# Transposing and splitting mixer outputs among the last attention units instead of after them

## The chip, the cores and the metric

The kernel runs on one NeuronCore of a Trainium2 chip. Five engines matter: PE (matrix products; its weight loads are listed apart as PEld), ACT (activations and copies), DVE (elementwise work and reductions), POOL (a little elementwise work early in each layer) and SP, which here only issues transfers from memory. Each engine runs its own list of instructions in the order written; they meet through semaphores. The metric is the device time of one execution in microseconds (us). Before the change it is 1871.74 us, the median of three runs from 1871.17 to 1871.94.

## The reference

A hybrid diffusion backbone of two layers on 256 latent and 256 context tokens of width 1024. Cut to what matters here, a layer `l` is

```python
h = modulate(rmsnorm(x, norm_mix[l]), mod[0], mod[1])
pl = split_columns(h @ w_in[l])                     # one combined input projection
oa = diff_attention(pl[0:3], ...)                   # 4 heads of 128: columns 0..511
ob = latent_attention(pl[3:6], ...)                 # 4 heads of 64:  columns 512..767
og = hgrn2(pl[6:11], ...)                           # recurrence:     columns 768..1023
x = x + mod[2] * (concatenate([oa, ob, og], -1) @ w_out[l])
h = modulate(rmsnorm(x, norm_ffn[l]), mod[3], mod[4])
x = x + mod[5] * (swiglu(h) if l == 0 else moe_swiglu(h))   # dense; then top 2 of 8 experts
```

`diff_attention` ends with an RMSNorm over each head's 128 columns and a gain. In layer 0 context tokens take the same path (four token tiles of 128); in layer 1 only the two latent tiles have outputs.

## The kernel before, in words

All large products are float32 made of three reduced-precision products: each operand is split into a rounded high part and the rest, and PE adds hi*hi, lo*hi and hi*lo. A split therefore costs one ACT copy (`..._hi`) and, after it, one DVE subtraction (`..._lo`). Weights come in slabs of 128x2048, loaded by SP into a ring of three buffers `raw` (L717), split by ACT at L450 into `w_hi` and by DVE at L453 into `w_lo`, rings of three too. The `Splitter` (`up_to`) waits for the slab's load and for its ring place.

The attention of a layer is a pipeline of units, one per token tile and head: 32 in layer 0 (16 differential, then 16 latent), 16 in layer 1 (8 and 8). In step `u` of its loop PE issues `scores(u)` (L1257 differential, L1260 latent), the transposes of the probabilities of unit u-2 (L958 into `acc`), `values(u-3)` (L1282) and some products of the modulation matrix (L970). DVE takes the minimum of the scores (L2407), the reciprocal (L2420) and writes the scaled output of unit u-3 into `pj` (L2400, `finish`, signal `attended`); ACT takes the exponential (L1787) and copies the transposed probabilities (L1797, `probsT`). Spread over the latent units, ACT squares the differential outputs (L1806), DVE sums them (L2441), and DVE scales them by root and gain (L2452, L2453).

After the last unit the three engines meet at a barrier, `phase_end(..., "attn")`. Then comes what is called the tail here. For k = 0..7 (128 columns of the concatenated output each) PE transposes `pj` (L958 into `tmp`), ACT rounds the result into `hT_hi` (L1824), DVE subtracts into `hT_lo` (L2460). Between them ACT and DVE split the first two slabs of `w_out`, and ahead of k = 6 PE makes the rows of the residual gate, `gates(0)` (L1311), which ACT copies out (L1816). PE then waits for the last `hT_lo` and the gate rows, and `project` multiplies by the first half of `w_out` (L892, L896), slab by slab; the second half follows, and the feed-forward part. The lines just named hold in both layers; in layer 0 a k has four transposes, in layer 1 two.

The buffers `daqT` and `dakT` of the differential queries and keys lie where `hT_hi` will be, `mqT` and `mkT` of the latent ones where `hT_lo` will be, so nothing of `hT` could be written while latent units ran.

The barrier and the order of the tail on PE are these lines:

```python
pe.wait_ge(*sig("attended").at((l, len(us) - 1)))
phase_end(pe, "pe", "attn")
for k in range(KD):
    if k == 768 // P:
        gates(0)
    if k >= 4:
        pe.wait_ge(*sig("oT_lo").at((l, k - 4)))
    for t in act_t: ...            # transposes of pj
pe.wait_ge(*sig("oT_lo").at((l, KD - 1)))
```

Of the kernel before, what the change touches and what calls it, by code (L numbers as in the profile page):

```python
# [23 lines left out]
F32 = mybir.dt.float32  # L24
F32R = mybir.dt.float32r
ALU = mybir.AluOpType
# [3 lines left out]
P = 128  # L30
D = 1024
KD = D // P
# [120 lines left out]
def program(nc, dram, out, known, seen):  # L153
# [5 lines left out]
    with ExitStack() as ctx:  # L159
# [92 lines left out]
        dakT = over("dakT", [P, DA_HEADS, TOK], b)  # L252
        mqT = over("mqT", [MLA_QK, MLA_HEADS, TOK], b)
        mkT = over("mkT", [MLA_QK, MLA_HEADS, TOK], b)
        assert b[0] <= PJ
# [4 lines left out]
        k_tok = over("k_tok", [P, 2, MLA_HEADS, MLA_QK], b)  # L260
        cT = over("cT", [P, 2, 3, P], b)
        b = [FREE + 2 * TOK * 4]
        probs = over("probs", [P, 2, 2, TOK], b)
        probsT = over("probsT", [P, 2, 4, P], b)
        squared = over("squared", [P, 2, 512], b)
# [387 lines left out]

        block = ctx.enter_context(nc.Block())

        def expert_loads(sp):
            sp.wait_ge(*sig("oT_ps").at((DEPTH - 1, KD - 1)))
# [227 lines left out]
        def _(pe):  # L885
# [107 lines left out]
            for l in range(DEPTH):  # L993
# [291 lines left out]

                for u in range(len(us) + 3):
# [13 lines left out]
                pe.wait_ge(*sig("attended").at((l, len(us) - 1)))  # L1300
                pe.wait_ge(*sig("mod_cols").at(("group", l, len(MOD_GROUPS[l]) - 1)))
                phase_end(pe, "pe", "attn")

                def gates(i):

                    for q, (j, n) in enumerate(gate_parts(l)):
                        if q >= 2:
                            pe.wait_ge(*sig("gate_all").at((l, i, q - 2)))
                        for k in range(4):
                            g = mod_cols[:, l, 3 * i + 2, 4 * n + k, j:j + 1].broadcast_to([P, P])  # L1310
                            mm = nc.tensor.matmul((tmp if i else acc)[2 + q % 2][:, k * P:(k + 1) * P], g, ident, start=True, stop=True)  # L1311
                        mm.then_inc(*sig("gate_ps").did((l, i, q)))


                for k in range(KD):
                    if k == 768 // P:
                        gates(0)
                    if k >= 4:
                        pe.wait_ge(*sig("oT_lo").at((l, k - 4)))
                    col = k * P if k < 768 // P else C_HG + k * P - 768  # L1320
                    for t in act_t:
                        mm = transpose_into(tmp[k % 4][:, t * P:(t + 1) * P], pj[:, t, col:col + P])
                    mm.then_inc(*sig("oT_ps").did((l, k)))
                pe.wait_ge(*sig("oT_lo").at((l, KD - 1)))
                pe.wait_ge(*sig("gate_all").at((l, 0, len(gate_parts(l)) - 1)))
# [3 lines left out]
                        lambda t: (0, 512), lambda t: sig("acc_added").at((l, "out", 0, t)))  # L1329
# [10 lines left out]
                else:  # L1340
                    for part in range(2):
                        pe.wait_ge(*sig("scaled").at((l, 1, part)))
                    for q in range(4):
# [214 lines left out]
        def _(act):  # L1558
# [80 lines left out]
            for l in range(DEPTH):  # L1639
# [135 lines left out]

                us = units(l)
                for u in range(len(us) + 2):
# [23 lines left out]
                    v = u - 2 - len(act_t) * DA_HEADS  # L1801
                    if 0 <= v < len(act_t):
# [4 lines left out]
                    if v == len(act_t) + 1:  # L1807
                        act.wait_ge(*sig("mean").at(("da", l)))
                        nc.scalar.activation(da_stats[:, 32:48], da_stats[:, 16:32], ACT.Sqrt).then_inc(*sig("root").did(("da", l)))
                act.wait_ge(*sig("probsT").at((l, len(us) - 1)))  # L1810
                phase_end(act, "act", "attn")

                def gates(i):
                    for q, (j, n) in enumerate(gate_parts(l)):
                        act.wait_ge(*sig("gate_ps").at((l, i, q)))
                        nc.scalar.activation(gate_row(l, i, j)[:, n * 512:(n + 1) * 512], (tmp if i else acc)[2 + q % 2][:, :], ACT.Copy).then_inc(*sig("gate_all").did((l, i, q)))  # L1816

                for k in range(KD):
                    if k == 768 // P:
                        gates(0)  # L1820
                    if k in (2, 4):
# [752 lines left out]
```

## Time and profile before

| | before |
|---|---|
| median of three runs (lowest, highest) | 1871.74 us (1871.17, 1871.94) |
| the profiled execution's own time | 1873.15 us |
| its span | 1871.3 us |
| mean granted PE clock | 0.983 |
| busy: PE, DVE, ACT, POOL | 96%, 66%, 54%, 5% of the span |
| chain that ended last | PE 89%, DVE 4%, ACT 3%, issue 3% |
| layer 0: barrier to first product with `w_out` | 337.67 to 352.12 us |
| layer 1: barrier to first product with `w_out` | 1010.64 to 1020.97 us |

Times inside the profile count from the start of the span. PE's busy time runs to the modelled end of each product, so a PE shown busy is not PE at its peak, and at the lower of the two clock levels the same work is shown as more busy time. The granted clock of a stretch (column PEclk) is a share of 2.4 GHz; 0.50 is the lower level, 1.2 GHz. The wait named behind an instruction is the one that came last before it.

### The profile page before, as it was taken

To read this page: it belongs to the slowest core of one execution; us is meant where nothing else is said; L and a number is where in the kernel's file an instruction comes from. 1 tells how busy PE (TensorE), PEld (TensorE's weight loads), DVE (VectorE), ACT (ScalarE), POOL (GpSimd) and SP (SyncE) were. 2 spreads that over 40 slices of the span, in tenths; PEclk is the share of its full clock that TensorE was granted. 3 is DMA by queue.
4 is the path that set the end of the run, shared out by engine and by line. 5 is a ranking of instruction groups with operands and counts; after the bars stand their busy time and mean duration, and the time that the engine had idled before them with its cause. 6 is when DMAs were issued, how large, how long until landed. Compare 5 with 4: busy or idle time off the path is not lost.

```text
span 1871.3 us, 25801 instructions
## 1 busy us (share of the span) xinstructions
PE 1793.5 (96%) x9086; PEld 1439.7 (77%) x9086; DVE 1242.2 (66%) x1460; ACT 1001.3 (54%) x1171; POOL 99.6 (5%) x148
## 2 busy tenths in 40 slices
PE   6999999899999999999998899999999999999997
PEld 3888745778888888887746778887888888888886
DVE  3665566463334333654564588988999889889997
ACT  4543255353221222553344477777777777777775
POOL 0263000000000000034000000000000000000000
PEclk9999999999999999999998799999999999999999
DMA  9312276222223222231284289999999999999997
GB/s 342 113 60 82 68 262 223 78 69 90 92 99 125 90 79 80 91 126 46 94 264 161 104 294 370 369 357 336 358 366 364 334 367 364 367 336 354 368 367 262
DMA packets 213166, 410.33 MB, mean 219 GB/s; under 512 B 13760, under 2 KB 62016, under 8 KB 213056
## 3 DMA queue, kind: packets, MB, share of 16 engines
q1 hardware_dynamic: 213056, 408.76, 62.6%
q8 instruction: 82, 1.34, 0.3%
q14 instruction: 28, 0.23, 0.0%
HBM read 407.66 MB, written 1.05 MB: 218 GB/s over the span
## 4 chain that ended last, share of the span: by engine, by line
PE 89%; DVE 4%; ACT 3%; issue 3%; DMA 1%; SPq 0%; POOL 0%; ACTq 0%; DVEq 0%; PEldq 0%
PE acc L818 25%; PE acc L892 20%; PE acc L822 13%; PE acc L896 10%; PE acc L970 2%; PE tmp L958 2%; PE acc L1282 2%; PE acc L1062 1%; PE tmp L1111 1%; PE acc L1040 1%; PE acc L958 1%; PE tmp L812 1%; PE tmp L1145 1%; ACT w_hi L450 1%; PE tmp L1260 1%
## 5 line engine op out<-in xcount | busy, mean ns | idle before, releaser
L1996 DVE TENSOR_TENSOR w_lo<-e_raw,w_hi 128x2048 fp32r<-128x2048 f32 (+1 forms) x288 | 599.5, 2110 | 72.4 <-ACT w_hi L1503 71.4
L1503 ACT ACTIVATE w_hi<-e_raw 128x2048 fp32r<-128x2048 f32 (+1 forms) x288 | 504.8, 1774 | 148.5 <-PE acc L822 148.2
L892 PE MATMUL acc<-w_hi,hT_hi 128*128 128x512 f32 (+3 forms) x752 | 294.5, 393 | 8.0 <-DVE hT_lo L2460 6.5
L892 PE MATMUL acc<-w_hi,hT_lo 128*128 128x512 f32 (+3 forms) x752 | 288.4, 385 | 0.0
L818 PE MATMUL acc<-w_hi,hg_hi 128*128 128x512 f32 x704 | 278.4, 395 | 5.3 <-issue 3.8
L818 PE MATMUL acc<-w_hi,hg_lo 128*128 128x512 f32 x704 | 274.4, 390 | 0.0
L453 DVE TENSOR_TENSOR w_lo<-raw,w_hi 128x2048 fp32r<-128x2048 f32 (+2 forms) x68 | 152.8, 2264 | 109.3 <-ACT w_hi L450 109.1
L896 PE MATMUL acc<-w_lo,hT_hi 128*128 128x512 f32 (+3 forms) x752 | 196.8, 384 | 2.2 <-DVE w_lo L453 2.2
L822 PE MATMUL acc<-w_lo,hg_hi 128*128 128x512 f32 x704 | 188.9, 390 | 1.0 <-DVE w_lo L1996 1.0
L892 PEld LDWEIGHTS acc<-w_hi,hT_hi 128*128 128x128 f32 x752 | 142.8, 190 | 40.3 <-DVE hT_lo L2460 7.1
L450 ACT ACTIVATE w_hi<-raw 128x2048 fp32r<-128x2048 f32 (+2 forms) x68 | 125.6, 1871 | 88.5 <-PE acc L896 88.5
L896 PEld LDWEIGHTS acc<-w_lo,hT_hi 128*128 128x128 f32 x752 | 140.1, 189 | 29.1 <-DVE w_lo L453 2.8
L892 PEld LDWEIGHTS acc<-w_hi,hT_lo 128*128 128x128 f32 x752 | 142.8, 190 | 25.3
L818 PEld LDWEIGHTS acc<-w_hi,hg_hi 128*128 128x128 f32 x704 | 132.2, 188 | 33.5 <-issue 5.1
L822 PEld LDWEIGHTS acc<-w_lo,hg_hi 128*128 128x128 f32 x704 | 131.9, 188 | 29.9 <-DVE w_lo L1996 2.2
L818 PEld LDWEIGHTS acc<-w_hi,hg_lo 128*128 128x128 f32 x704 | 132.3, 188 | 26.3
L818 PE MATMUL acc<-w_hi,eT_hi 128*128 128x512 f32 x352 | 138.6, 394 | 0.0
L818 PE MATMUL acc<-w_hi,eT_lo 128*128 128x512 f32 x352 | 137.2, 390 | 0.0
L822 PE MATMUL acc<-w_lo,eT_hi 128*128 128x512 f32 x352 | 108.6, 390 | 0.0
L2506 DVE TENSOR_TENSOR aT_lo<-tmp,aT_hi 128x512 fp32r<-128x512 f32 x22 | 14.2, 686 | 122.2 <-ACT aT_hi L1865 122.2
L1410 POOL TENSOR_TENSOR dec<-cum,cum_k 128x256 f32<-128x256 f32 (+1 forms) x72 | 49.3, 705 | 784.5 <-DVE cum_k L2253 732.0
L822 PEld LDWEIGHTS acc<-w_lo,eT_hi 128*128 128x128 f32 x352 | 66.1, 188 | 14.1
(328 smaller groups left out, 2347.4 us busy)
## 6 DMA issues: line engine op xcount, KB each, us to landing
e_raw<-moe_w_gate SPq DMA_DIRECT2D x183, 512.0 KB, 6.4
e_raw<-moe_w_up SPq DMA_DIRECT2D x180, 512.0 KB, 6.2
e_raw<-moe_w_down SPq DMA_DIRECT2D x176, 512.0 KB, 6.2
raw<-w_mod SPq DMA_DIRECT2D x86, 512.0 KB, 4.8
raw<-w_in SPq DMA_DIRECT2D x44, 512.0 KB, 4.6
raw<-ffn_w_gate SPq DMA_DIRECT2D x22, 512.0 KB, 4.0
raw<-ffn_w_up SPq DMA_DIRECT2D x22, 512.0 KB, 5.0
raw<-ffn_w_down SPq DMA_DIRECT2D x20, 512.0 KB, 5.1
```

The source lines that it names most:

```text
L450: nc.scalar.activation(hi, src, ACT.Copy).then_inc(*hi_split.did(i))
L453: nc.vector.tensor_tensor(lo, src, hi.bitcast(F32), ALU.subtract).then_inc(*lo_split.did(i))
L818: nc.tensor.matmul(bank[:, :], st[:, k0 + kk, :], e_moving(w_hi, q, kk, n0), start=(first and kk == 0 and st is st_hi), stop=False)
L822: mm = nc.tensor.matmul(bank[:, :], st_hi[:, k0 + kk, :], e_moving(w_lo, q, kk, n0), start=False, stop=(last and kk == nk - 1))
L892: nc.tensor.matmul(bank[:, 0:bb - a], st[:, k0 + kk, t * P:(t + 1) * P], hi[:, kk, a:bb], start=(first and kk == 0 and st is st_hi), stop= ...
L896: mm = nc.tensor.matmul(bank[:, 0:bb - a], st_hi[:, k0 + kk, t * P:(t + 1) * P], lo[:, kk, a:bb], start=False, stop=(last and kk == nk - 1))
L958: return nc.tensor.transpose(dst, src, ident[0:src.shape[0], 0:src.shape[0]])
L970: mm = nc.tensor.matmul(bank[32 * kk:32 * kk + 32, :], cond_act[:, 4 * kh + kk, o:o + 32], view(raw, i, 4, 512)[:, kk, :], start=(first an ...
L1282: mm = nc.tensor.matmul(acc[2][:, 0:v.shape[1]], probsT[:, u % 2, s, :], v, start=(s == 0), stop=(s == nk - 1))
L1410: return nc.gpsimd.tensor_tensor(o, a, b, ALU.subtract)
L1503: ins = nc.scalar.activation(hi, src, ACT.Copy)
L1996: ins = tt(lo, src, hi.bitcast(F32), ALU.subtract)
```

## The change

The eight blocks of 128 output columns are put into groups: eight groups of one in layer 0, four of two in layer 1 (`mix_groups`), so a group is always four transposes, one copy of 128x512 and one subtraction of 128x512. The recurrence's columns (k = 6, 7) come first, then the differential ones (0 to 3), the latent ones (4, 5) last. A table `MIX_UNIT` names the step of the unit loop in which PE issues each group: 19, 20, 30, 31, 32, 33 in layer 0, and 11, 16, 17 in layer 1; 32, 33, 16 and 17 are steps past the last `scores`. ACT rounds and DVE subtracts one step later while units remain, and after their loops for the rest. The groups use PSUM banks that latent units leave free. ACT splits the first `w_out` slab in its last step with an exponential, DVE one step before its last `finish`; the second slab follows at the loops' ends. The barrier goes. `gates(0)` moves from the tail to between the two slabs of the first `w_out` product, and `project` waits for the groups 0 to 3 before slab 0 and for all before slab 1. `mqT` and `mkT` move to other memory, `cT` and `squared` with them. In layer 1 the sum of squares starts earlier and the scaling one step earlier. The first expert loads wait for the last group's transposes, as before.

The core of the difference:

```diff
+        MIX_UNIT = {0: (19, 20, 30, 31, 32, 33), 1: (11, 16, 17)}
+        DA_SQUARE = {0: (18, 19, 20, 21), 1: (8, 11)}
+        DA_ROOT = {0: 23, 1: 13}
+        DA_SCALE = {0: (25, 26, 27, 28), 1: (14, 15)}
...
+                def mix_transposes(i):
+                    ks, bank = mix_groups(l)[i], mix_bank(l, i)
+                    n = 512 // len(ks)
+                    if i >= 2 and ks[0] not in (4, 5):
+                        pe.wait_ge(*sig("oT_lo").at((l, i - 2)))
+                    elif i < 2:
+                        pe.wait_ge(*sig("exp").at((l, len(act_t) * DA_HEADS - 1)))
+                    if ks[0] == 0:
+                        pe.wait_ge(*sig("da_scaled").at((l, len(act_t) - 1)))
+                    if ks[0] == 4:
+                        pe.wait_ge(*sig("exp").at((l, len(us) - 1)))
...
                 for u in range(len(us) + 3):
                     if u < len(us):
                         scores(u)
...
                     if u >= 3:
                         values(u - 3)
+                    if u in MIX_UNIT[l]:
+                        mix_transposes(MIX_UNIT[l].index(u))
...
                 pe.wait_ge(*sig("attended").at((l, len(us) - 1)))
+                for i in range(len(MIX_UNIT[l]), len(mix_groups(l))):
+                    mix_transposes(i)
                 pe.wait_ge(*sig("mod_cols").at(("group", l, len(MOD_GROUPS[l]) - 1)))
-                phase_end(pe, "pe", "attn")
...
-                        lambda t: (0, 512), lambda t: sig("acc_added").at((l, "out", 0, t)))
+                        lambda t: (0, 512), lambda t: sig("acc_added").at((l, "out", 0, t)), lambda s: gates(0),
+                        lambda k: sig("oT_lo").at(mix_at(l, 3 if k < 4 else 5)))
...
+                def mix_high(i):
+                    ks, bank = mix_groups(l)[i], mix_bank(l, i)
+                    n = 512 // len(ks)
+                    act.wait_ge(*sig("oT_ps").at((l, i)))
+                    nc.scalar.activation(hT_hi[:, ks[0]:ks[-1] + 1, a0:], bank[:, :].rearrange("p (c n) -> p c n", n=n), ACT.Copy).then_inc(*sig("oT_hi").did((l, i)))
...
+                    if u - 1 in MIX_UNIT[l] and u - 1 < len(us):
+                        mix_high(MIX_UNIT[l].index(u - 1))
+                    if u == len(us) - 1:
+                        split.up_to(slab_at[("out", l, 0, 0)])
...
-                phase_end(act, "act", "attn")
+                split.up_to(slab_at[("out", l, 0, 1)])
+                for i in range(len(mix_groups(l))):
+                    if i >= len(MIX_UNIT[l]) or MIX_UNIT[l][i] >= len(us):
+                        mix_high(i)
...
+                    if u - 1 in MIX_UNIT[l] and u - 1 < len(us):
+                        mix_rest(MIX_UNIT[l].index(u - 1))
+                    if u == len(us) + 1:
+                        split.up_to(slab_at[("out", l, 0, 0)])
+                for i in range(len(mix_groups(l))):
+                    if i >= len(MIX_UNIT[l]) or MIX_UNIT[l][i] >= len(us):
+                        mix_rest(i)
+                split.up_to(slab_at[("out", l, 0, 1)])
```

PE at the end of layer 0's attention, before, behind the last `scores` (`acc<-const,probs` are a unit's transposes, `acc<-pj,probsT` its values, `tmp<-const,pj` the transposes of outputs, `mod_cols` the gate rows):

```order
L958 MATMUL acc<-const,probs 128x128 x4
L1282 MATMUL acc<-pj,probsT 128x64 x4
L958 MATMUL acc<-const,probs 128x128 x4
L1282 MATMUL acc<-pj,probsT 128x64 x4
L958 MATMUL acc<-const,probs 128x128 x4
L1282 MATMUL acc<-pj,probsT 128x64 x8
L958 MATMUL tmp<-const,pj 128x128 x24
L1311 MATMUL acc<-const,mod_cols 128x128 x16
L958 MATMUL tmp<-const,pj 128x128 x8
L892 MATMUL acc<-w_hi,hT_hi 128x512
```

and the same place now (line numbers are those of the changed file; L983 into `tmp` are the groups, four transposes each):

```order
L983 MATMUL acc<-const,probs 128x128 x4
L1307 MATMUL acc<-pj,probsT 128x64 x4
L983 MATMUL tmp<-const,pj 128x128 x4
L983 MATMUL acc<-const,probs 128x128 x4
L1307 MATMUL acc<-pj,probsT 128x64 x4
L983 MATMUL tmp<-const,pj 128x128 x4
L983 MATMUL acc<-const,probs 128x128 x4
L1307 MATMUL acc<-pj,probsT 128x64 x4
L983 MATMUL tmp<-const,pj 128x128 x4
L1307 MATMUL acc<-pj,probsT 128x64 x4
L983 MATMUL tmp<-const,pj 128x128 x8
L917 MATMUL acc<-w_hi,hT_hi 128x512
```

Three single groups now stand among the last units' work, two behind it, and the gate rows have left this place.

ACT at the same place before (`probsT` are the copies of a unit, `w_hi` the rounding of a weight slab, `hT_hi` of an output block):

```order
L1787 ACTIVATE probs,unit_stats<-tmp,unit_stats 128x512
L1797 ACTIVATE probsT<-acc 128x512 x3
L1824 ACTIVATE hT_hi<-tmp 128x512 x2
L450 ACTIVATE w_hi<-raw 128x2048
L1824 ACTIVATE hT_hi<-tmp 128x512 x2
L450 ACTIVATE w_hi<-raw 128x2048
L1824 ACTIVATE hT_hi<-tmp 128x512 x2
L1816 ACTIVATE gate_all<-acc 128x512 x4
```

and now:

```order
L1832 ACTIVATE probs,unit_stats<-tmp,unit_stats 128x512
L1842 ACTIVATE probsT<-acc 128x512
L1819 ACTIVATE hT_hi<-tmp 128x512
L457 ACTIVATE w_hi<-raw 128x2048
L1842 ACTIVATE probsT<-acc 128x512
L1819 ACTIVATE hT_hi<-tmp 128x512
L1842 ACTIVATE probsT<-acc 128x512
L457 ACTIVATE w_hi<-raw 128x2048
L1819 ACTIVATE hT_hi<-tmp 128x512 x4
L1867 ACTIVATE gate_all<-tmp 128x512 x4
L457 ACTIVATE w_hi<-raw 128x2048
```

The first slab's rounding and two roundings of outputs now stand among the last three `probsT` copies, which were together before. On DVE, in the same way, the subtraction of slab 0 stands ahead of the last unit's `finish`.

## Rows read from the trace of the kernel before

**Rows 1.** The page: share of the span of the chain that ended last.

```profile
PE 89%; DVE 4%; ACT 3%; issue 3%; DMA 1%; SPq 0%; POOL 0%; ACTq 0%; DVEq 0%; PEldq 0%
```

**Rows 2.** PE's timeline, layer 0: start, us, line, operation, count, [idle before <- releaser].

```profile
323.91 1.13 PE L1260 MATMUL tmp<-mkT,mqT 96*128 96x512 f32 x2
...
326.15 1.08 PE L1260 MATMUL tmp<-mkT,mqT 96*128 96x512 f32 x2
...
332.73 0.63 PE L958 MATMUL acc<-const,probs 128*128 128x128 f32 x4 [0.90 <-ACT probsT L1797]
...
336.28 1.08 PE L1282 MATMUL acc<-pj,probsT 128*128 128x64 f32 x8 [0.47 <-DVE pj L2400]
337.83 4.44 PE L958 MATMUL tmp<-const,pj 128*128 128x128 f32 x24 [0.47 <-PEq L496]
...
346.52 2.49 PE L1311 MATMUL acc<-const,mod_cols 128*128 128x128 f32 x16 [2.47 <-ACT gate_all L1816]
348.80 1.92 PE L958 MATMUL tmp<-const,pj 128*128 128x128 f32 x8
352.12 0.50 PE L892 MATMUL acc<-w_hi,hT_hi 128*128 128x512 f32 x1 [1.41 <-DVE hT_lo L2460]
```

**Rows 3.** PE's timeline, layer 1.

```profile
1002.68 1.09 PE L958 MATMUL acc<-const,probs 128*128 128x128 f32 x4
1003.55 1.81 PE L1282 MATMUL acc<-pj,probsT 128*128 128x64 f32 x8
...
1020.97 0.80 PE L892 MATMUL acc<-w_hi,hT_hi 128*128 128x512 f32 x1 [5.08 <-DVE hT_lo L2460]
```

**Rows 4.** ACT's timeline, layer 0, last units and tail.

```profile
331.32 0.69 ACT L1787 ACTIVATE probs<-tmp,unit_stats 128x512 f32<-128x512 f32 x1 [2.05 <-DVE unit_stats L2407]
...
333.39 0.60 ACT L1797 ACTIVATE probsT<-acc 128x512 f32<-128x512 f32 x1 [0.81 <-PE acc L958]
...
339.04 0.60 ACT L1824 ACTIVATE hT_hi<-tmp 128x512 fp32r<-128x512 f32 x1 [3.65 <-PE tmp L958]
...
340.33 1.90 ACT L450 ACTIVATE w_hi<-raw 128x2048 fp32r<-128x2048 f32 x1
```

**Rows 5.** DVE's timeline, layer 0, last units and tail.

```profile
337.39 0.28 DVE L2400 TENSOR_SCALAR pj<-acc,unit_stats 128x64 f32<-128x64 f32 x1 [1.26 <-PE acc L1282]
...
347.35 2.28 DVE L453 TENSOR_TENSOR w_lo<-raw,w_hi 128x2048 fp32r<-128x2048 f32 x1
350.52 0.69 DVE L2460 TENSOR_TENSOR hT_lo<-tmp,hT_hi 128x512 fp32r<-128x512 f32 x1 [0.89 <-ACT hT_hi L1824]
```

**Rows 6.** ACT and DVE, layer 1, last units.

```profile
1001.95 0.59 ACT L1797 ACTIVATE probsT<-acc 128x512 f32<-128x512 f32 x1
...
1002.88 0.28 DVE L2400 TENSOR_SCALAR pj<-acc,unit_stats 128x64 f32<-128x64 f32 x1 [3.23 <-PE acc L1282]
```

**Rows 7.** The chain of waits, 372 to 420 us: start, us, what.

```profile
374.18 3.64 PE tmp L1311 x32
```

**Rows 8.** Stretches: length, busy PE, PEld, DVE, ACT, POOL, PEclk, DMA share, GB/s.

```profile
412.00:777.00 365.00, 364.62 (x1662) 302.78 (x1661) 132.20 (x148) 103.09 (x131) 0.00 (x0) 1.00 0.28 91
...
1002.00:1005.00 3.00, 3.00 (x16) 2.94 (x16) 1.99 (x5) 1.13 (x3) 0.00 (x0) 0.50 0.00 0
...
1011.00:1014.00 3.00, 3.00 (x17) 2.78 (x17) 0.76 (x2) 2.42 (x3) 0.00 (x0) 0.57 0.00 0
...
1020.00:1023.00 3.00, 2.03 (x5) 1.64 (x6) 2.97 (x6) 0.35 (x1) 0.00 (x0) 0.56 1.08 328
1023.00:1026.00 3.00, 3.00 (x13) 2.42 (x12) 0.40 (x1) 0.00 (x0) 0.00 (x0) 0.87 1.02 385
...
1092.00:1188.00 96.00, 96.00 (x436) 79.15 (x435) 88.54 (x63) 70.61 (x52) 0.00 (x0) 1.00 1.02 370
```

**Rows 9.** Buffer `raw`, 300 to 352 us: its loads (ns, first and last start); time to landing.

```profile
L717 SPq DMA_DIRECT2D raw<-w_out x8: 367/420/472, 315.4 to 346.7; - x8
...
DMA to landing us min/median/max: 3.8/4.8/5.8
```

More of the change, by code:

```diff
@@ L1815, in gates @@
                         act.wait_ge(*sig("gate_ps").at((l, i, q)))
[L1816 to L1821, printed above, removed]
-                        split.up_to(slab_at[("out", l, 0, (k - 2) // 2)])
-                    act.wait_ge(*sig("oT_ps").at((l, k)))
-                    nc.scalar.activation(hT_hi[:, k, a0:], tmp[k % 4][:, a0:], ACT.Copy).then_inc(*sig("oT_hi").did((l, k)))
+                        nc.scalar.activation(gate_row(l, i, j)[:, n * 512:(n + 1) * 512], tmp[2 + q % 2][:, :], ACT.Copy).then_inc(*sig("gate_all").did((l, i, q)))
+                gates(0)
                 if l == 0:
@@ L2391, in _, with mix_rest @@
                 us = units(l)
+                def mix_rest(i):
+                    ks, bank = mix_groups(l)[i], mix_bank(l, i)
+                    n = 512 // len(ks)
+                    dve.wait_ge(*sig("oT_hi").at((l, i)))
+                    src = bank[:, :].rearrange("p (c n) -> p c n", n=n)
+                    tt(hT_lo[:, ks[0]:ks[-1] + 1, S0:], src, hT_hi[:, ks[0]:ks[-1] + 1, S0:].bitcast(F32), ALU.subtract).then_inc(*sig("oT_lo").did((l, i)))
                 def finish(u):
@@ L2452, in _ @@
                         linked(tt(da_o, da_o, da_stats[:, 48 + 4 * t:52 + 4 * t].unsqueeze(2).broadcast_to([P, DA_HEADS, P]), ALU.mult))
-                        linked(tt(da_o, da_o, rows[:, l, o_:o_ + w_].unsqueeze(1).broadcast_to([P, DA_HEADS, P]), ALU.mult))
-                dve.wait_ge(*sig("mod_cols").last())
-                dve.wait_ge(*sig("attended").last())
-                phase_end(dve, "dve", "attn")
-                def mix_rest(k):
-                    dve.wait_ge(*sig("oT_hi").at((l, k)))
-                    tt(hT_lo[:, k, S0:], tmp[k % 4][:, S0:], hT_hi[:, k, S0:].bitcast(F32), ALU.subtract).then_inc(*sig("oT_lo").did((l, k)))
-                for k in range(KD):
-                    mix_rest(k)
-                    if k in (3, 5):
-                        split.up_to(slab_at[("out", l, 0, (k - 3) // 2)])
+                        tt(da_o, da_o, rows[:, l, o_:o_ + w_].unsqueeze(1).broadcast_to([P, DA_HEADS, P]), ALU.mult).then_inc(*sig("da_scaled").did((l, v)))
+                    if u - 1 in MIX_UNIT[l] and u - 1 < len(us):
[6 more added lines that the diff above has]
+                split.up_to(slab_at[("out", l, 0, 1)])
                 def add_gated(key, t, n):
```

61 lines of the change are left out of this document (37 added, 24 removed).

## The prediction

> **What bounds the kernel now.** I read the page's chain first: 89% of it is PE [rows 1]. Then the long stretches that follow the change: in the dense feed-forward PE is busy for 364.62 of 365 us, among the experts for 96.00 of 96, at full clock [rows 8]. There nothing is to be had, and nothing that is gained earlier is given back: these stages start when their input is there and then run at PE's pace. So the change is worth what it takes out of PE's time at the two ends of attention, which I read from the timelines. There PE waits: in layer 0 for 2.47 us on the copy of the gate rows and for 1.41 us on the last subtraction [rows 2], in layer 1 for 5.08 us on the last subtraction [rows 3]. The first product with `w_out` starts at 352.12 us in layer 0 [rows 2] and at 1020.97 us in layer 1 [rows 3]. These two times are what I move.
>
> **The change, part by part: layer 0.** The prices: four transposes of one group 0.63 us on PE, like a unit's four, and a unit's values 1.08 [rows 2]; a copy of 128x512, `probsT` or `hT_hi`, 0.60 and a slab's rounding 1.90 on ACT [rows 4]; an output subtraction 0.69, a slab's 2.28 on DVE [rows 5]. I add some 0.15 us where one engine hands to the next, and the next unit's transposes may start up to 0.2 before the last values end.
>
> The groups in units 19 and 20 stand where PE is the busy engine; I take them as nearly fully exposed: 2 x 0.63 = 1.3, less 0.1 that fits a gap, 1.2. Two more stand in units 30 and 31. The first of them pushes the last unit's scores by about 0.55, so that its exponential starts at 331.85 instead of 331.32 [rows 4]. From there ACT goes: the exponential and the read of its sum to 332.6, `probsT` to 333.1, the copy of group 2 to 333.7, the rounding of slab 0 to 335.5, and only then the next `probsT`, to 336.1, where before it was done at 333.39 + 0.60 = 334.0 [rows 4]. PE transposes the last unit until 336.9, ACT copies it until 337.5; PE does the values of unit 30, a group and, behind the `finish` of unit 30 at 338.1, the last values until 339.3. DVE has taken up slab 0 at 338.1 and is held by it until 340.4; the last `finish` ends at 340.7, where before it ended at 337.67 [rows 5]: with all that is put into it, the drain is 3.0 us longer. PE's last two groups run until 342.0, the two subtractions that slab 0 still needs (groups 4 and 5) until 342.1, and the product starts at 342.25. With the 1.2 from above that is 343.45, 8.7 us earlier than 352.12.
>
> This is not all gain. The four parts of the gate rows, until now among the tail's transposes, go between the two slabs. Nothing covers them there, since PE itself is the bound: 3.64 us, the price of the same four parts of the second gate at full clock [rows 7]. What slab 1 needs is early by then: the last subtractions by about 345, its weights by 347, against 358 when PE asks. Layer 0: 8.7 - 3.6 = 5.1. (Cross-check: the gaps that PE shows in that stretch add to 0.90 + 0.47 + 0.47 + 2.47 + 1.41 = 5.7, of which my walk keeps 2.9; the other 2 us are work that ran stretched, 4.44 + 1.92 for eight groups of 0.63, and 2.49 for two gate parts of 1.82 [rows 2, 7].)
>
> **Layer 1.** One group stands in a unit (11): 0.7 with what it delays on DVE. The drain runs at half clock already: four transposes 1.09, values 1.81 [rows 3]. ACT is free from 1002.54 [rows 6]; the rounding of slab 0 takes it until 1004.45 and holds the next `probsT` until 1005.05. PE: values and group 1 until 1006.3, last transposes until 1007.2, values until 1008.85, group 2 until 1009.8, last values until 1011.5. DVE splits slab 0 from 1009.2 to 1011.5 and ends the last `finish` at 1011.85; group 3 takes PE until 1013.1, the subtractions of groups 1 and 2 DVE until 1013.25, and the product starts at 1013.4. With 0.7 that is 1014.1, 6.9 us earlier. The gate rows, half as many, take 1.8: 5.1 left. The scaling of differential outputs lies in DVE's waits: its second tile follows the `finish` at 1002.88 [rows 6], is done by 1004.6, and group 1 needs it at 1005.2.
>
> **What goes along.** The barrier itself costs the 0.47 us that PE shows ahead of its first transposes [rows 2]; it is in the times above. The loads of `w_out` start at 315.4 and land within 5.8 us [rows 9]: slab 0 is there by 322 and asked for at 333.7 at the earliest. The next slabs' loads wait for splits that now end earlier. The first expert loads wait for the last group, so they too come some 5 us earlier. The moved buffers add no instruction.
>
> **The clock.** In layer 1 the first product took 0.80 us, and its first two stretches of 3 us were granted 0.56 and 0.87 [rows 3, 8]: 2.0 us busy at 0.56 and 3 at 0.87 lose 1.3 us. In layer 0 it took 0.50 and lost nearly nothing [rows 2]. The product now follows a drain with several gaps in both layers, so the slow start may come to layer 0 too: between 0 and 1.3 us. I take 0.9, since layer 1's row, a half-empty drain and then the product, is the nearer one. In layer 1 I leave it as it is.
>
> **Sum.** 5.1 + 5.1 - 0.9 = 9.3 us off the profiled execution: 1873.15 - 9.3 = 1863.85. The median of the runs is 1.4 us below that execution, and nothing in the change touches this difference, so I forecast 1871.74 - 9.3, about **1862.5 us**.
>
> **Rivals.**
> *The clock holds (faster).* For it: layer 1's drain gets three groups more. Two values and three sets of four transposes lie there on PE's path at half clock; at full clock they are worth 2 x (1.81 - 1.08) + 3 x (1.09 - 0.63) = 2.8 us less, slab 0's slow start another 1.3, and in layer 0 my 0.9 falls away: 1862.5 - 5.0 = 1857.5. Against it: from 1002 to 1005 PE was busy for all 3.00 us and was granted 0.50; only around 1011 to 1014, packed with transposes, did it come back [rows 8]. The Trainium skill, "TensorE: Matmul & The Clock Gate", section "What's actually happening", says that the throttled state is the default and that activity releases it; by that the denser drain comes out at this rival's time. By these rows the trace agrees only in part.
> *The roundings sit on the path in full.* ACT's 1.90 and DVE's 2.28 per layer, 8.4 in all, stand among copies that PE needs. My walk has 3.0 and 1.2 of it; if the rest comes on top, 4.2 is lost: 1866.7. For it: ACT and DVE keep the written order. Against it: DVE waited 1.26 us ahead of its last `finish` [rows 5] and ACT 0.81 ahead of a `probsT` [rows 4], so a part must vanish.
> *Each group costs its whole relay (slower).* PE's transposes, then ACT's copy, then DVE's subtraction, with hand-overs: 0.63 + 0.60 + 0.69 + 0.3 = 2.2 us, and the subtraction stands ahead of the next unit's minimum, which the next exponential and then PE need. If units wait for all of it, a group costs 1.6 more than the 0.63 that I count, and nine groups stand inside the loops: 14 us, so some 5 us slower than before, about 1876.6. It decides from 9.3 / 9 = 1.0 us extra a group. Against it: even short latent units follow each other by 326.15 - 323.91 = 2.2 us on PE [rows 2], as long as the relay, so a wait of a few tenths is likelier; and past the last scores there is no minimum left to delay.
> *No change.* The first slab isn't there when ACT asks, and the old start comes back: 1871.7. Rows 9 leave 11 us of room.
>
> **How the numbers follow.** Chances: forecast 0.63, clock holds 0.14, roundings in full 0.13, relay 0.05, no change or something between 0.05. A measurement of this kernel tells some 0.2% from no change, 3.7 us: below 1868.0 is faster, above 1875.5 slower. Forecast, first rival and nearly all of the second are faster, 0.88; no change 0.08; slower 0.04. The range takes in the first rival, the second and a little more for the drain, whose length is the least certain term: 1857.5 to 1868.0.
>
> **What would show it.** In the changed profile: the first product with `w_out` near 343.5 and 1014 us; gate rows of 3.6 and 1.8 us behind the first slab; no idle of PE over 2 us between the last scores and that product; about 0.6 us more per unit that holds a group; in layer 0's drain the next to last `probsT` some 2 us late. It is wrong if units with a group stretch by a microsecond or more, if the product waits for `hT_lo` or `w_lo` as long as now, or if later stages don't start earlier by what the two ends gained.

## The result, and the profile after

| | before | after |
|---|---|---|
| median (lowest to highest), five runs each on one chip | 1871.74 us (1871.17 to 1874.3) | 1855.75 us (1854.93 to 1861.7) |
| profiled execution, its span | 1873.15, 1871.3 us | 1855.14, 1853.3 us |
| mean granted PE clock | 0.983 | 0.990 |
| first product with `w_out`, layer 0 and layer 1 | 352.12 and 1020.97 us | 342.37 and 1006.10 us |

The ratio of the runs is 0.9917, 95% interval 0.9903 to 0.9931. The change gives 16.0 us where 9.3 were forecast, and the time lies 1.75 us below the range. Its sign was right, its size was not.

The page's chain after reads as before [rows 1], with a per cent less of issue:

```profile
PE 89%; DVE 4%; ACT 3%; issue 2%; DMA 1%; SPq 0%; POOL 0%; ACTq 0%; DVEq 0%
```

PE's timeline in layer 0 (start, us, line, operation, count, [idle before <- releaser]; L1285 are scores, L1307 values, L983 transposes, L917 products with `w_out`) answers to [rows 2]:

```profile
330.79 1.10 PE L1285 MATMUL tmp<-mkT,mqT 96*128 96x512 f32 x2
...
336.84 0.63 PE L983 MATMUL acc<-const,probs 128*128 128x128 f32 x4 [0.86 <-ACT probsT L1842]
337.31 1.00 PE L1307 MATMUL acc<-pj,probsT 128*128 128x64 f32 x8
...
338.78 1.08 PE L1307 MATMUL acc<-pj,probsT 128*128 128x64 f32 x8
341.08 1.20 PE L983 MATMUL tmp<-const,pj 128*128 128x128 f32 x8 [1.23 <-DVE pj L2451]
342.37 0.77 PE L917 MATMUL acc<-w_hi,hT_hi 128*128 128x512 f32 x1
```

The waits of 2.47 and 1.41 us are gone; the longest that is left is 1.23 us, on the last `finish`. The first product took 0.77 us instead of 0.50: the slow start came to layer 0, as the prediction's clock term had it. The gate rows stand between the slabs, in the chain of waits (start, us, what), at the price of [rows 7]:

```profile
354.94 3.63 PE tmp L1361 x32
```

ACT's timeline shows the first slab's rounding (L457) between the copies of units 30 and 31, which answers to [rows 4]:

```profile
333.34 0.59 ACT L1842 ACTIVATE probsT<-acc 128x512 f32<-128x512 f32 x1
333.81 0.60 ACT L1819 ACTIVATE hT_hi<-tmp 128x512 fp32r<-128x512 f32 x1
334.29 1.92 ACT L457 ACTIVATE w_hi<-raw 128x2048 fp32r<-128x2048 f32 x1
336.09 0.61 ACT L1842 ACTIVATE probsT<-acc 128x512 f32<-128x512 f32 x1
```

In layer 1 PE's timeline answers to [rows 3]:

```profile
992.65 1.11 PE L1285 MATMUL tmp<-mkT,mqT 96*128 96x512 f32 x2
995.07 0.63 PE L983 MATMUL acc<-const,probs 128*128 128x128 f32 x4 [1.31 <-ACT probsT L1842]
995.53 1.00 PE L1307 MATMUL acc<-pj,probsT 128*128 128x64 f32 x8
997.21 1.03 PE L983 MATMUL acc<-const,probs 128*128 128x128 f32 x4 [0.67 <-ACT probsT L1842]
998.03 1.81 PE L1307 MATMUL acc<-pj,probsT 128*128 128x64 f32 x8
999.63 1.06 PE L983 MATMUL tmp<-const,pj 128*128 128x128 f32 x4
...
1001.03 1.00 PE L1307 MATMUL acc<-pj,probsT 128*128 128x64 f32 x8
...
1002.51 1.08 PE L1307 MATMUL acc<-pj,probsT 128*128 128x64 f32 x8
1004.81 0.66 PE L983 MATMUL tmp<-const,pj 128*128 128x128 f32 x4 [1.23 <-DVE pj L2451]
1006.10 0.47 PE L917 MATMUL acc<-w_hi,hT_hi 128*128 128x512 f32 x1 [0.63 <-DVE hT_lo L2442]
```

Here is what the prediction had not. Values took 1.81 us or more throughout this drain (the stretch behind the last scores, in which the units run out) before [rows 3]; after, only those at 998.03 did, and from 1001.03 they take 1.00 and 1.08. The first product took 0.47 instead of 0.80. The stretches of the same drain (length, busy PE, PEld, DVE, ACT, POOL, PEclk, DMA share, GB/s), for [rows 8]:

```profile
995.00:998.00 3.00, 2.26 (x16) 2.18 (x17) 1.32 (x3) 2.21 (x4) 0.00 (x0) 0.88 0.00 0
998.00:1001.00 3.00, 3.00 (x18) 3.00 (x17) 0.61 (x3) 1.35 (x2) 0.00 (x0) 0.55 0.00 0
1001.00:1004.00 3.00, 2.56 (x22) 2.21 (x20) 1.93 (x2) 2.77 (x3) 0.00 (x0) 1.00 0.00 0
1004.00:1007.00 3.00, 1.56 (x8) 1.22 (x9) 2.82 (x6) 1.20 (x3) 0.00 (x0) 1.00 0.37 67
1007.00:1010.00 3.00, 3.00 (x15) 2.47 (x14) 2.02 (x1) 0.00 (x0) 0.00 (x0) 1.00 1.05 328
```

The record of the granted clock in the trace shows 1.2 GHz (half clock from here on) for 13.7 us of that drain before and for 3.4 us after.

The last scores of both layers before, from PE's timeline, and behind those of layer 1 the gap ahead of unit 13's transposes:

```profile
329.45 1.10 PE L1260 MATMUL tmp<-mkT,mqT 96*128 96x512 f32 x2
...
997.65 1.10 PE L1260 MATMUL tmp<-mkT,mqT 96*128 96x512 f32 x2
1000.08 1.09 PE L958 MATMUL acc<-const,probs 128*128 128x128 f32 x4 [1.32 <-ACT probsT L1797]
```

Stage by stage, from the starts in PE's timeline (gate rows: the second gate of layer 0; row products: the products with `scale_col` behind slab 1 of layer 1; predicted: what the prediction had for after minus before):

| stage, us | before | after | difference | predicted |
|---|---|---|---|---|
| layer 0, first to last scores of latent units | 38.32 | 39.22 | +0.9 | +1.75 |
| last scores to first product | 22.67 | 11.58 | -11.1 | -10.45 |
| first product to gate rows | 21.90 | 26.96 | +5.1 | +4.5 |
| layer 1, first to last scores of latent units | 21.32 | 21.77 | +0.45 | +0.7 |
| last scores to first product | 23.32 | 13.45 | -9.9 | -7.6 |
| first product to row products | 12.33 | 12.81 | +0.5 | +1.8 |

The two layers give 14.1 us, 5.1 and 8.9, against 4.2 and 5.1. The remaining 3.9 us of the span's 18.0 lie outside the change: the experts took 786.54 us before and 782.95 after (3.6), routing gave 1.2, layer 1's projections 0.8, the start and the end took 1.6 back.

Of layer 0's old tail the prediction's cross-check says that 2 us of it were work that "ran stretched". The stretches show that this was the clock as well (columns as above):

```profile
338.00:341.00 3.00, 3.00 (x15) 3.00 (x16) 1.23 (x2) 1.76 (x3) 0.00 (x0) 0.50 0.00 0
348.00:351.00 3.00, 2.71 (x14) 2.31 (x12) 2.11 (x2) 1.76 (x4) 0.00 (x0) 0.50 0.96 327
```

### The profile page after: what moved, and what is told of

Same layout as the page of the kernel before. It is cut to its first block, busy times and chain, and to the rows that moved or that the text cites. A ratio compares the mean times of both kernels' runs of the same rounds, so it can differ in the third digit from the quotient of the medians.

```text
span 1853.3 us, 25782 instructions
## 1 busy us (share of the span) xinstructions
PE 1782.8 (96%) x9086; PEld 1429.4 (77%) x9086; DVE 1240.6 (67%) x1456; ACT 1000.0 (54%) x1167; POOL 100.8 (5%) x148
## 3 DMA queue, kind: packets, MB, share of 16 engines
q8 instruction: 80, 1.31, 0.3%
## 4 chain that ended last, share of the span: by engine, by line
PE 89%; DVE 4%; ACT 3%; issue 2%; DMA 1%; SPq 0%; POOL 0%; ACTq 0%; DVEq 0%
PE acc L843 26%; PE acc L917 20%; PE acc L847 13%; PE acc L921 10%; PE tmp L983 2%; PE acc L995 2%; PE acc L1307 1%; PE acc L1087 1%; PE tmp L1136 1%; PE acc L1065 1%; PE acc L983 1%; PE tmp L837 1%; PE tmp L1170 1%; PE tmp L1285 1%; DVE w_lo L460 1%
## 5 line engine op out<-in xcount | busy, mean ns | idle before, releaser
L917 PE MATMUL acc<-w_hi,hT_hi 128*128 128x512 f32 (+3 forms) x752 | 294.3, 393 | 2.2 <-ACT w_hi L457 1.5
L917 PE MATMUL acc<-w_hi,hT_lo 128*128 128x512 f32 (+3 forms) x752 | 288.2, 385 | 0.0
L457 ACT ACTIVATE w_hi<-raw 128x2048 fp32r<-128x2048 f32 (+2 forms) x68 | 125.6, 1869 | 87.5 <-PE acc L921 87.5
L917 PEld LDWEIGHTS acc<-w_hi,hT_hi 128*128 128x128 f32 x752 | 142.5, 189 | 34.2 <-issue 2.6
L917 PEld LDWEIGHTS acc<-w_hi,hT_lo 128*128 128x128 f32 x752 | 142.7, 190 | 25.3
L1909 ACT ACTIVATE aT_hi<-tmp 128x512 fp32r<-128x512 f32 x22 | 12.0, 595 | 120.4 <-PE tmp L983 120.4
```

What stands on the lines that cost most here:

```text
L457: nc.scalar.activation(hi, src, ACT.Copy).then_inc(*hi_split.did(i))
L917: nc.tensor.matmul(bank[:, 0:bb - a], st[:, k0 + kk, t * P:(t + 1) * P], hi[:, kk, a:bb], start=(first and kk == 0 and st is st_hi), stop= ...
```

## The experiments

My theory after the result: the walk through the queues was about right, and what it missed is TensorE's clock, in layer 1's drain above all. The rival: the walk undercounts what the new order gives, and the clock merely follows. Each run is compared with the kernel before on the same chip; fillers are transposes of a constant into a bank nobody reads, so they only add work.

**Each layer alone, and the buffers alone.** The layer named in OLD keeps the old tail; the buffers stay moved.

```
-        MIX_UNIT = {0: (19, 20, 30, 31, 32, 33), 1: (11, 16, 17)}
+        OLD = (1,)      # e2; (0,) in e3; (0, 1) in e10
+        # layers in OLD: one k per group, behind the last unit, bank tmp[k % 4]; barrier;
+        # gates(0) ahead of k = 6 into acc; slabs rounded at k = 2, 4 (ACT) and behind k = 3, 5 (DVE)
```

> The change in layer 0 alone; layer 1 keeps the old barrier, the old order of transposes, gate rows and roundings behind its last unit (the buffers stay where the change put them). Theory clock: layer 0 gives the 5 us that the walk has for it, and about 1 us of clock in layer 1's projections; layer 1's drain stays at half clock for some 13 us: 1865 to 1867 us. Theory order: what the walk undercounted lies in both layers alike, half of 16: about 1863.7 us.

> The change in layer 1 alone; layer 0 keeps the old barrier, order, gate rows and roundings. Theory clock: layer 1 gives about 9 us by itself (5 of the walk, the rest because its drain is granted full clock and slab 0 starts at full clock), and 0 to 3 us more in the stages behind it: 1860 to 1863 us. Theory order: half of 16, about 1863.7 us, with the half-clock stretch of the drain as long as before.

> The moved buffers alone: both layers keep the old barrier, order, gate rows and roundings. If they cost and give nothing, as the prediction has it: 1871.5 to 1873.5 us, and the stages behind row transposes show by how much such stages differ between executions of one order of instructions. If they give part of the gain (by the addresses that engines read and write): below 1870 us.

Layer 0 alone: 1866.48 us, ratio 0.9967 (0.9956 to 0.9978), 6.2 us. Layer 1 alone: 1862.45 us, 0.9946 (0.9932 to 0.9959), 10.1 us. The two add up, and they aren't halves: layer 1 gives more than layer 0, although the walk had them equal. Both times lie where the theory of the clock expected them. In the first the drain of layer 1 stays at half clock for 13.6 us, and last scores to product takes 23.24 us, as before; in the second it takes 13.44, as in the changed kernel. Slab 0 differs, though. With layer 1 alone it ran slow, and product to row products took 15.26 us where the changed kernel's profile has 12.81 for the same instructions. Its first product, and the stretch around it (columns as above):

```profile
1012.38 0.76 PE L923 MATMUL acc<-w_hi,hT_hi 128*128 128x512 f32 x1 [0.17 <-DVE hT_lo L2477]
...
1012.00:1015.00 3.00, 2.83 (x7) 2.15 (x7) 2.36 (x3) 0.60 (x1) 0.00 (x0) 0.50 0.88 276
```

The buffers alone: 1873.07 us, 0.9998 (0.9989 to 1.0007), nothing, as predicted; last scores to product in layer 1 is 23.24 us again. There and in other kernels with unchanged experts that stage took between 782.8 and 785.4 us, so the 3.6 us that it differs by between the two profiles above is most likely what one profiled execution differs by from the next.

**Does the clock make the drain long?** Ten transposes fill the gap of 1.32 us ahead of unit 13 in the kernel before.

```
                     if u < len(us):
                         scores(u)
+                    if l == 1 and u == 15:
+                        fill(tmp[1], 10)
```

> The kernel before, with one addition: ten 128x128 transposes of a constant into a bank that nobody reads, in layer 1 between the last scores and the transposes of unit 13, where PE idles for 1.32 us ahead of 1000.08 us. PE only gets more work. Theory clock (the granted clock of layer 1's drain is where the unforeseen gain lies): with the gap filled the drain is granted full clock. From 1000.08 to 1013.46 four sets of transposes fall from 1.09 to about 0.63, four values from 1.81 to about 1.0 and the twelve transposes from 2.87 to about 1.8; part of that becomes waits for ACT and DVE. The first product with w_out in layer 1 starts 3 to 6 us earlier than 1020.97, the kernel takes 1866 to 1869 us. Theory order (the new order of the instructions gives all of it, the clock only follows): no gain, 0 to 0.4 us for the added transposes, 1871.7 to 1872.1 us.

1869.23 us, ratio 0.9986 (0.9976 to 0.9996): 2.6 us, between 0.7 and 4.5, and just above the time expected. PE's timeline of layer 1 in this kernel:

```profile
1001.37 1.26 PE L958 MATMUL tmp<-const 128*128 128x128 f32 x10
1002.85 0.63 PE L958 MATMUL acc<-const,probs 128*128 128x128 f32 x4 [0.23 <-ACT probsT L1803]
1003.32 1.00 PE L1282 MATMUL acc<-pj,probsT 128*128 128x64 f32 x8
...
1020.03 0.80 PE L892 MATMUL acc<-w_hi,hT_hi 128*128 128x512 f32 x1 [5.29 <-DVE hT_lo L2466]
```

and two stretches of its drain (columns as above):

```profile
1003.00:1006.00 3.00, 2.33 (x22) 2.22 (x21) 1.50 (x4) 1.61 (x4) 0.00 (x0) 1.00 0.00 0
1009.00:1012.00 3.00, 2.12 (x17) 1.63 (x16) 1.04 (x3) 1.28 (x3) 0.00 (x0) 1.00 0.00 0
```

The drain is granted 1.00, and from the last scores to the product it takes 19.60 us instead of 23.32, with more to do. The order is that of before: so 3.7 us of the old tail were clock. (The product itself starts only 0.94 us earlier than before, as the stages ahead of the last scores, which the edit doesn't touch, took 2.8 us longer in this execution.) The walk-only rival falls here.

**What gives the clock back in the changed kernel?** First all three groups of layer 1 behind the last unit, then only the two of the drain; then PE work at the drain's two places in the kernel before.

```
-        MIX_UNIT = {0: (19, 20, 30, 31, 32, 33), 1: (11, 16, 17)}
+        MIX_UNIT = {0: (19, 20, 30, 31, 32, 33), 1: ()}       # e6; 1: (11,) in e12
```

```
                         values(u - 3)
+                    if l == 1 and u in (16, 17):              # e13, kernel before
+                        fill(tmp[3], 4)
```

> The changed kernel with layer 1's first three groups issued behind its last unit instead of in units 11, 16 and 17; all else stays. Theory clock (the groups in the drain are what lets the clock come back): the half-clock stretch that starts ahead of unit 13's transposes lasts some 10 us or more again, last scores to first product 17 to 19 us against 13.45, about 1859 to 1861 us. Theory order (groups under the units save their own time, the clock is not decided by them): the half-clock stretch stays at 3.4 us, last scores to product 14.5 to 15.5, about 1857 us.

> The changed kernel with layer 1's groups 1 and 2 issued behind its last unit; group 0 stays in unit 11, long before the drain. Theory drain (the two groups in units 16 and 17 are what keeps the clock in layer 1's drain): as with all three groups behind, the half-clock stretch starts ahead of unit 13's transposes and lasts over 10 us, last scores to product 16.5 to 18, about 1863 us. Theory unit 11 (the group there only moves the moment at which the gap comes, and that decides): the stretch stays at 3.4 us, last scores to product 14 to 15.5, 1856.5 to 1858 us.

> The kernel before with four transposes of a constant each in units 16 and 17 of layer 1, where the change puts its groups; nothing is put into the idle gap ahead of them, and nothing of the change is done. Theory drain: PE's extra work there, not the change's order, brings the clock back: a half-clock stretch of 3.4 to 6.8 us instead of 13.65, last scores to product 20.5 to 22 instead of 23.32, 1869 to 1871 us. Theory order: two times four transposes at half clock are added to a drain that stays at half clock: last scores to product 23.3 to 25, 1873 to 1875 us.

All three behind: 1865.73 us, ratio 0.9958 (0.9944 to 0.9971), half of the gain gone, and some 5 us above what either theory expected; half clock for 20 us, last scores to product 18.11, as the theory of the clock had it. Stretches of it:

```profile
999.00:1002.00 3.00, 3.00 (x16) 2.93 (x15) 0.46 (x2) 2.08 (x4) 0.00 (x0) 0.50 0.00 0
...
1011.00:1014.00 3.00, 2.22 (x10) 1.57 (x8) 1.79 (x3) 1.41 (x4) 0.00 (x0) 0.50 0.87 308
1014.00:1017.00 3.00, 2.57 (x6) 2.12 (x7) 2.84 (x3) 0.41 (x1) 0.00 (x0) 0.50 0.64 113
```

The last of these is slab 0, at half clock too. With the group of unit 11 kept: 1859.71 us, 0.9938 (0.9919 to 0.9956); half clock for 10 us, last scores to product 15.79, which lies between what the two theories expected. The clock fell behind unit 13, as in the changed kernel, and not ahead of it; so the work ahead of the drain has a part in when it falls, and the two groups in the drain in how long it stays down. The filler in the kernel before shows the second by itself (the three profiles with the old tail and no filler have 13.7, 13.6 and 17 us): half clock for 7 us instead of 13.7, last scores to product 21.90 instead of 23.32:

```profile
1001.00:1004.00 3.00, 3.00 (x16) 2.93 (x16) 2.07 (x6) 0.60 (x1) 0.00 (x0) 0.50 0.02 5
1005.00:1008.00 3.00, 2.61 (x23) 2.26 (x21) 1.06 (x3) 0.60 (x1) 0.00 (x0) 1.00 0.00 0
```

In the whole time it is hardly seen: 1870.19 us, 0.9992 (0.9982 to 1.0001).

**The changed kernel's own gap.** The same filler in layer 1, and four more transposes ahead of unit 14.

```
+                    if l == 1 and u == 15:
+                        fill(tmp[3], 10)
+                    if l == 1 and u == 16:
+                        fill(tmp[3], 4)
```

> The changed kernel with ten transposes of a constant in layer 1's gap ahead of the transposes of unit 13 (1.31 us idle ahead of 995.07) and four ahead of those of unit 14 (0.67 us idle ahead of 997.21), into a free bank. Theory clock: the half-clock stretch that is left there (997.3 to 1000.7) goes, the product with w_out in layer 1 starts 1 to 2 us earlier than 1006.10, the kernel takes 1853.5 to 1855 us. Theory order: 0 to 0.5 us slower than the changed kernel, 1855.7 to 1856.3 us.

1857.02 us, ratio 0.9914 (0.9898 to 0.9929): no gain, my theory's number was missed. Last scores to product fell from 13.45 to 12.36, but product to row products rose from 12.81 to 14.29: the clock now fell at the gap of 1.23 us behind the last values, and slab 0, which is nothing but PE, ran slow. That the filling handed the slow stretch on isn't shown: with layer 1 alone, and nothing filled, slab 0 ran slow too.

**Two single pieces.** The barrier back behind the last unit of both layers, all else as changed; and slab 0 rounded behind the last unit.

```
+                phase_end(pe, "pe", "attn")     # e5, ahead of the groups behind the loop; act, dve likewise
```

```
-                    if u == len(us) - 1:        # e7, ACT; u == len(us) + 1 on DVE
-                        split.up_to(slab_at[("out", l, 0, 0)])
...
+                split.up_to(slab_at[("out", l, 0, 0)])   # behind the loop, ahead of slab 1 (ACT); behind mix_rest (DVE)
```

> The changed kernel with the three-engine barrier put back behind the last unit of both layers; groups and roundings stay under the units. If the barrier is worth only what the prediction gave it (0.47 us of idle PE per layer): about 1857 us, at most 1858. If the barrier is where the unforeseen gain lies (it lets PE's tail begin before ACT and DVE have finished theirs): 2 to 4 us per layer, 1860 us or more.

> The changed kernel with the rounding of w_out's first slab (ACT's 1.90 and DVE's 2.28 us) behind the last unit in both layers, where the prediction's walk had it lengthen the drain by 3.0 us in layer 0 and 1.2 in layer 1. If the walk was right, the drain is that much shorter and DVE's subtraction stands ahead of the product instead: within 1 us of the changed kernel per layer, 1854.5 to 1857.5 us. If the roundings cost the drain nothing: 1.5 to 2 us slower per layer, about 1859 us.

The barrier costs far more than its 0.47 us: 1864.48 us, ratio 0.9956 (0.9941 to 0.9971). ACT's timeline shows why (layer 0):

```profile
343.34 1.91 ACT L457 ACTIVATE w_hi<-raw 128x2048 fp32r<-128x2048 f32 x1 [3.04 <-PEq L503]
345.16 2.04 ACT L1820 ACTIVATE hT_hi<-tmp 128x512 fp32r<-128x512 f32 x4
```

ACT waits 3.04 us for the others instead of rounding slab 1, and then the outputs' copies stand behind that rounding. Last scores to product is 2.7 us longer in each layer, and slab 0 runs at half clock in both. So removing the barrier is part of what makes the rest work: once roundings stand under the units, an engine that waits at a barrier is late with them.

The late rounding: 1861.09 us, 0.9941 (0.9927 to 0.9954), by the ratios 4.5 us worse than the change as it is, and above both expectations. The time from the last scores to the transposes behind the last `finish` fell by 1.9 us in layer 0 (from 10.29 to 8.40) and by 0.85 in layer 1 (12.16 to 11.31), where the prediction counted 3.0 and 1.2 us of the roundings. In both layers 0.85 of it is the wait on the last `finish`, which DVE held back while it split slab 0 (1.23 us with the change, 0.38 here); the other 1.04 in layer 0 is ACT's, ahead of the last values. In exchange PE waits ahead of the product, 2.33 and 2.77 us on DVE, here in layer 1:

```profile
1006.22 0.66 PE L983 MATMUL tmp<-const,pj 128*128 128x128 f32 x4 [0.38 <-DVE pj L2450]
1009.64 0.47 PE L917 MATMUL acc<-w_hi,hT_hi 128*128 128x512 f32 x1 [2.77 <-DVE hT_lo L2441]
```

So the product comes 0.2 us later in layer 0 and 1.3 in layer 1; another 1.6 us is slab 0 of layer 1, which ran slow here.

**All gaps filled, in both kernels.** Fillers in both drains, at the start of layer 1's projections and in routing, each sized to its gap; in the kernel before also in layer 0's wait on the gate rows and ahead of the first product.

```
+                fill(acc[0], 8 if l else 10)            # behind the last values
                 pe.wait_ge(*sig("attended").at((l, len(us) - 1)))
...
+                if t == 0:
+                    fill(acc[0], 20)                    # routing
                 pe.wait_ge(*sig("h_rows").at(2 + t))
```

> The changed kernel with transposes of a constant in PE's idle gaps, into free banks: both drains (ten and ten ahead of the last groups of layer 0 and 8 in layer 1, ten and four ahead of the transposes of units 13 and 14), the two waits at the start of layer 1's projections (11 and 14), the two waits of the routing stage (20 ahead of the token rows, 20 ahead of the choice). In all 97 of 0.12 us, none needed for the output. Theory clock: these gaps are what brings half clock in the stages behind them; slab 0 of both layers, the first chunk of layer 1, routing and gathering run at full clock; up to 1.5 + 1.5 + 1.5 + 6, so 1845 to 1851 us. Theory order: the fillers cost what doesn't fit the gaps: 1856 to 1859 us.

> The kernel before with transposes of a constant in PE's idle gaps at the places of the run with all gaps filled, and in its own: ten and four ahead of units 13 and 14 of layer 1, eight ahead of the barrier, 18 in layer 0's wait on the gate rows, ten (layer 0) and 38 (layer 1) ahead of the first product with w_out, 25 at the start of layer 1's projections, 40 in the routing stage. Theory clock: it gains what the long half-clock stretches cost it, 3.7 in layer 1's drain, 1.3 in its first slab, 1.4 in its projections, about 4 in routing: 1859 to 1863 us; then the change is worth 10 to 12 us between the two filled kernels, near the walk without its clock terms. Theory order: fillers give it what they gave the changed kernel, 6.4 us, about 1866 us, and the change is worth 16 us there too.

> The run with all gaps filled, with routing refined: four and seven more transposes ahead of the two products with the router of the first tile, 14 instead of 20 ahead of the choice (there they ended about a microsecond late), five more ahead of the gather. If the half clock that is left in routing (three stretches of 3.4 us) comes from these gaps: 1846 to 1848 us. If it comes from the narrow products with the router themselves: 1848.5 to 1849.5 us.

The changed kernel with its gaps filled takes 1849.32 us, ratio 0.9873 (0.9858 to 0.9888): it beats both kernels, with 97 needless transposes. The kernel before, filled: 1861.02 us, 0.9941 (0.9927 to 0.9954). Both drains and both first slabs are then granted 1.00; of the kernel before:

```profile
997.00:1000.00 3.00, 2.78 (x25) 2.57 (x25) 1.39 (x4) 1.50 (x4) 0.00 (x0) 1.00 0.00 0
...
1014.00:1017.00 3.00, 2.68 (x12) 2.18 (x13) 2.71 (x4) 0.00 (x0) 0.00 (x0) 1.00 1.04 320
```

and of the changed kernel:

```profile
996.00:999.00 3.00, 2.63 (x26) 2.42 (x23) 1.08 (x4) 2.19 (x3) 0.00 (x0) 1.00 0.00 0
...
1004.00:1007.00 3.00, 3.00 (x14) 2.46 (x14) 2.45 (x2) 0.00 (x0) 0.00 (x0) 1.00 0.99 317
```

With these stretches at full clock on both sides the change is worth 1861.02 - 1849.32 = 11.7 us (by the ratios, each to the kernel before on its own chip, 12.7). By stages: layer 0's product comes 9.47 - 0.88 = 8.6 us earlier (21.05 to 11.58; units 38.30 to 39.18) and the way to the gate rows is 3.67 longer, 4.9 net; layer 1's product comes 7.40 - 0.44 = 7.0 us earlier (19.78 to 12.38; units 21.33 to 21.77) and the way to the row products is 1.74 longer, 5.2 net. Together that is 10.1, where the walk without its clock term had 10.2. The refined version gained nothing that is certain, and less than was expected: 1849.7 us, 0.9881 (0.9866 to 0.9896). Its profile shows routing at full clock:

```profile
1030.00:1040.00 10.00, 9.43 (x80) 8.47 (x77) 7.35 (x13) 4.66 (x12) 0.00 (x0) 1.00 0.17 53
1040.00:1052.00 12.00, 9.66 (x77) 8.95 (x77) 10.01 (x40) 5.34 (x12) 0.00 (x0) 1.00 0.12 36
```

and a span of 1845.1 us, but two of its four runs took 1847.2 and 1847.5 us at a mean clock of 0.998 and 0.997, two 1851.9 and 1852.5 at 0.992 and 0.993. Where these two lost the clock wasn't profiled.

## Why the prediction had the waits right and the size wrong

The median gain is 6.7 us larger than forecast (16.0 against 9.3). Of this 3.8 us are layer 1 and 0.9 layer 0, by the two profiles; the rest, about 2 us, lies outside the change.

- **The step that failed is the clock of layer 1's drain.** "The drain runs at half clock already" was carried over as if it belonged to the place. It depends on what PE does there, as the fillers in the old drain show (1.00 instead of 0.50), and the change alters just that. The product came 2.3 us earlier behind the last scores than the walk had it (13.45 against 15.7), and so it did with layer 1 alone (13.44). Counted from the last scores, PE ended group 1 0.6 us ahead of the walk (8.04 against 8.65) and the last values 2.9 us ahead (10.94 against 13.85): most of it was won behind 1000.7 us, where the clock was back. Filling the old drain's gap measured 3.7 us for the half clock of the whole old tail. The rival *the clock holds* named this, with 1857.5 us, and was given a chance of 0.14; its layer 0 part, no slow start, did not come. Its argument against, that PE was busy for 3.00 us at 0.50 and the clock didn't come back, was read from a drain without the groups.
- **Slab 0's clock in layer 1** ("in layer 1 I leave it as it is") is another matter. In the profile after it ran at full clock, which brought 1.3 us back, so that the gate rows, 1.71 us from their start to slab 1's, cost 0.5 net. With the 2.3 that is 3.6 of the 3.8 us by which layer 1 was too low. But with layer 1 alone the same instructions ran slow there, so this part is not shown to be the change's; it differs from profile to profile.
- **The clock in layer 0** went as the term said: the slow start came, and the way to the gate rows grew by 5.1 us, 3.63 of gate rows and 1.4 of slow start (0.9 forecast). In the kernel with layer 0 alone, with the same instructions, it didn't come: the first product took 0.47 us.
- **Layer 0's walk** was 1.5 us long. The three groups in the units cost 0.9 us, not 1.75, so 0.3 each instead of nearly 0.6; the drain was some 0.6 shorter. The next-to-last `probsT` started at 336.09, 2.7 us later than before [rows 4] and, without the 0.44 us by which this stage started late, 2.3; 2.1 was forecast.
- **The walk's two results hold at full clock**: 8.6 and 3.7 against the forecast 8.7 and 3.6 in layer 0, 7.0 and 1.7 against 6.9 and 1.8 in layer 1. In both layers the agreement of the first number is luck in part. In layer 0 the 8.7 was counted from the old tail with its two slow stretches, which cost 1.6 us (22.67 against 21.05 with fillers), and the walk was 1.5 us long; the two cancel. In layer 1 the walk was made at half clock on both sides, which adds about 3.5 us to each.
- **Roundings in full** and **each group costs its relay** fell: no unit stretched by a microsecond, and without the rounding the drain shortens by 1.9 and 0.85 us, less than the 3.0 and 1.2 that the walk had. **No change** fell too, since ACT takes up slab 0 at 334.29.
- **No idle of PE over 2 us** held, 1.31 at most. **The barrier's 0.47 us** was true of the old order only; in the new one it would cost 2.7 us a layer.
- **What lies outside**: of the remaining difference between the median gain of 16.0 and the two layers' 14.1 I can place only the stages, projections and routing, where half clock was shorter in the profile after (3.4 against 6.8 us, and 17 against 20.5). It is not shown that the change brings that, and more likely it varies by itself: the old order with eight fillers (e13) showed 3.4 and 17 us, the new layer 1 alone (e3) 6.8 and 20.5.

The Trainium skill, "TensorE: Matmul & The Clock Gate", section "What's actually happening", says that the throttled state is the default and that activity releases it. The trace agrees, more fully than the prediction granted: 1.26 us of fillers in one gap held 1.00 through the old drain, though once it was down, PE shown busy for 3.00 of 3.00 us stayed at 0.50. The section "HAM oscillation — how this bites in real kernels" of the same page of the Trainium skill tells of a kernel that falls back to the slow clock behind each wait for a transfer. Here it fell behind waits on other engines, of 1.32 us and less.

## What to carry to other kernels

Where a stage between two dense stretches of PE shows the lower clock, don't price a change there with the durations of the profile alone: walk it once at each level, and ask whether the change fills or opens gaps of PE. Work moved into a drain is worth its own time and what the clock gives back; in the two profiles here that was 10 and some 4 us, 1.3 of which differed from profile to profile. So look at the granted clock of a stage in more than one profile before you give its time to the change. A look at the granted clock in steps of 3 us costs one view, and some useless transposes in the largest gaps tell in one run what the clock costs.

## What the runs showed that I had not expected

- More work made the kernel faster: fillers took 12.3 us off the kernel before (1873.3 to 1861.02; by the ratio 11.0) and 6.4 off the changed one (1855.75 to 1849.32; by the ratios 8.2).
- PE lost the full clock behind gaps of 0.67 to 1.32 us, but not behind every such gap: one of 1.27 us ahead of 313.54 us, among layer 0's units, left 1.00 standing in the profile before, while behind 1.26 us at the same place in the kernel with the buffers alone it fell. And a drain that showed PE busy for all of 3.00 us at 0.50 did not get it back, with the same 0.50 standing for 20 us in one kernel.
- A drain at full clock need not shorten the kernel: with the changed kernel's own gaps filled last scores to product was 1.1 us shorter and slab 0 1.5 us longer. Slab 0's clock differed between profiles of the same instructions, which no single profile could have told.
